# A transformer layer on eight cores: another order of its projections, and part of the up projection ahead

## The diff under test

The sample's rows are now requested on GpSimd's queue behind w_va, not on ScalarE's queue after w_ka has landed. The prompts' values are projected ahead of the sample's normalizations, and the sample's keys ("kaW") and queries ("qaO") ahead of the prompts' attention. That attention takes the first four head pairs of both prompts, then the last four; "qb", the sample's other projections, pieces of w_mod and the first "wo" are woven among its steps by number. The prompts' other "wo", their second normalization and modulation are woven into the sample's attention, with two pieces of w_mod. Five groups (LEAD) of the up projection are split: "uP" does their 512 prompt columns among the sample's attention and after it, "uO" their 258 sample columns later; "uC" does all columns of the other groups, alternating with "uO" at first. The down projection waits for each group's product at its own matmul. Buffers are laid out anew to make room; HB has three buffers for four loads. The stores of the prompts' keys wait until w_qb is in.

```diff
 PAIRS_O = [4, 5, 6, 7, 0, 1, 2, 3]
 UNITS_O = [(i, part) for i in PAIRS_O for part in (("c0", "c1", "b1", "b2") if i >= 4 else ("c0", "c1", "u1", "u2", "u3"))]
+UNITS_P = [(s, i) for h in range(2) for s in range(2) for i in range(4 * h, 4 * h + 4)]
 NUP = 16
+LEAD = 5
 
 
...
 
+def weave(steps, fill):
+
+    out = []
+    for k, st in enumerate(steps):
+        out += st + fill.pop(k, [])
+    assert not fill, fill
+    return out
+
+
 def schedule():
     s = [("ns", 0), ("ns", 1), ("tp", 0), ("ns", 2), ("tp", 1), ("ns", 3), ("tp", 2), ("tp", 3)]
     s += [("cm", 2), ("cm", 3), ("cm", 0), ("cm", 1), ("mod", 0)]
     s += [("K", t) for t in range(4)] + [("kv", t) for t in range(4)]
     for c in range(4):
         s += [("qa", c), ("KT", c)]
-    for k in range(8):
-        s += [("ns", 4 + k)] if k < 6 else []
-        s += [("V", k) if k < 4 else ("qb", k - 4)]
-        s += [("tp", 3 + k)] if 1 <= k < 7 else []
-    s += [("mod", 1)]
-
-    wp = [("qaO", c) for c in range(4)] + [("kaW", c, g) for c in range(4) for g in range(2)]
-    wp[4:4] = [("gt", 4), ("gt", 5)]
-    wp[12:12] = [("cm", 8), ("cm", 9)]
-    wp += [("qbO", c) for c in range(4)] + [("cm", 6), ("cm", 7), ("kbW", 0), ("kbW", 1), ("vbW",), ("vx",)]
-    wp += [("vaW", 0), ("vaW", 1), ("gt", 10), ("gt", 11)] + [("vaW", t) for t in range(2, 6)]
-    pa = attn(0, NUP)
-    done = 0
-    for k, st in enumerate(pa):
-        s += st
-        upto = (k + 1) * len(wp) // len(pa)
-        s += wp[done:upto]
-        done = upto
-
-    fill = [[("wo", 0, 0)], [("wo", 0, 1)], [("wo", 1, 0), ("ns", 10)], [("wo", 1, 1), ("t2", 0)],
-            [("wo", 2, 0), ("ns", 11)], [("wo", 2, 1), ("t2", 1)], [("wo", 3, 0), ("ns", 12)],
-            [("wo", 3, 1), ("t2", 2)]]
-    n = 0
-    for st in attn(NUP, NUP + len(UNITS_O)):
-        for x in st:
-            s.append(x)
-            if x[0] == "fin":
-                s += fill[n]
-                n += 1
-    s += [("ns", 13), ("t2", 3), ("m2P",)]
-    s += [("wh",), ("wo", 4, 0), ("wo", 4, 1), ("h1",), ("wo", 5, 0), ("wo", 5, 1), ("ns", 14)]
-    s += [("up", 0), ("h2",), ("ns", 15), ("t2", 4), ("up", 1), ("t2", 6), ("t2", 5), ("up", 2), ("m2O",)]
+    for t in range(4):
+        s += [("V", t), ("ns", 4 + t)]
+    s += [("tp", 4), ("ns", 8), ("tp", 5), ("ns", 9), ("tp", 6), ("tp", 7), ("tp", 8), ("tp", 9), ("mod", 1)]
+    s += [("kaW", c, g) for c in range(4) for g in range(2)] + [("qaO", c) for c in range(4)]
+
+    s += weave(attn(0, NUP), {
+        0: [("vaW", 0)], 1: [("gt", 4), ("gt", 5)], 2: [("vaW", 1)], 3: [("qb", 0)], 4: [("qb", 1)], 5: [("cm", 8)],
+        6: [("qb", 2)], 7: [("qb", 3)], 8: [("vaW", 2)], 9: [("cm", 9), ("kbW", 0)], 10: [("kbW", 1), ("qbO", 0)],
+        11: [("cm", 6), ("qbO", 1)], 12: [("vaW", 3)], 13: [("vbW",), ("vx",)], 14: [("cm", 7), ("qbO", 2)], 15: [("vaW", 4)],
+        16: [("qbO", 3), ("wo", 0, 0)], 17: [("wo", 0, 1)], 18: [("vaW", 5)]})
+    s += weave(attn(NUP, NUP + len(UNITS_O)), {
+        1: [("wo", 1, 0)], 2: [("wo", 1, 1)], 3: [("ns", 10)], 5: [("t2", 0)], 6: [("wo", 2, 0)], 7: [("wo", 2, 1)],
+        8: [("gt", 10)], 9: [("ns", 11)], 10: [("t2", 1), ("gt", 11)], 12: [("wo", 3, 0)], 13: [("wo", 3, 1)],
+        14: [("ns", 12)], 16: [("t2", 2)], 17: [("ns", 13)], 19: [("t2", 3)], 20: [("m2P",)], 22: [("uP", 0)], 26: [("uP", 1)],
+        30: [("uP", 2)], 34: [("uP", 3)], 37: [("uP", 4)], 38: [("uP", 5)]})
+    s += [("wh",), ("wo", 4, 0), ("wo", 4, 1), ("h1",), ("wo", 5, 0), ("wo", 5, 1), ("uP", 6), ("ns", 14), ("h2",), ("uP", 7), ("ns", 15)]
+    s += [("t2", 4), ("t2", 6), ("uP", 8), ("t2", 5), ("uP", 9), ("m2O",)]
+    for k in range(2 * NPAIR - 2 * LEAD):
+        s += [("uC", 2 * LEAD + k)] + ([("uO", k)] if k < 2 * LEAD else [])
+    s += [("dn", d, hf) for d in range(6) for hf in range(2)]
     return s
 
 
 SCHED = schedule()
-UP_PP = [3, 0, 1, 2]
+
+
+def up_pair(u):
+
+    k = u - 2 * LEAD
+    return k % 3 if k < 2 * LEAD else (k - 2 * LEAD) % 4
+
+
+DOWN_PP = [up_pair(40 + d % 4) for d in range(6)]
 
...
-                first = [act_norm if kc % 2 else dve_norm for kc in range(8)] + ["hW"] if st == ("qaO", 0) else None
-                ins = contract(pb[:, 0:NO], lambda kc: w[:, kc, cs], lambda kc: hT_W[:, kc, 255:513], first)
+                if k == "qbO":
+                    pe.wait_ge(l_w["qb"], "all")
+                ins = contract(pb[:, 0:NO], lambda kc: w[:, kc, cs], lambda kc: hT_W[:, kc, 255:513])
             elif k == "kaW":
                 cs, g0 = slice(st[1] * 128, (st[1] + 1) * 128), 384 * st[2]
-                ins = contract(pb[:, 0:384], lambda kc: w_s["ka"][:, kc, cs], lambda kc: hT_W[:, kc, g0:g0 + 384])
+                first = [act_norm if kc % 2 else dve_norm for kc in range(8)] + ["hW"] if st == ("kaW", 0, 0) else None
+                ins = contract(pb[:, 0:384], lambda kc: w_s["ka"][:, kc, cs], lambda kc: hT_W[:, kc, g0:g0 + 384], first)
             elif k == "kbW":
                 g0 = 127 + 257 * st[1]
...
-                if u == 0:
-                    for t in range(4):
-                        pe.wait_ge(act_ev if EV[("KT", t)] == "act" else dve_ev, ("KT", t))
-                        pe.wait_ge(act_ev if EV[("qb", t)] == "act" else dve_ev, ("qb", t))
+                for x in (("KT", 2 * s), ("KT", 2 * s + 1), ("qa", i) if i < 4 else ("qb", i - 4)):
+                    pe.wait_ge(act_ev if EV[x] == "act" else dve_ev, x)
                 for k2 in range(2):
...
 
-        def up_part(u, lo, hi):
+        def up(st):
+
+            k, u = st
             g, gv = u // 2, u % 2
-            pu = pp[UP_PP[u % 4]]
-            for kc in range(8):
-                ins = pe.e.matmul(pu[:, lo:hi], lhsT=wu[g % NWU][:, kc, gv, :], rhs=h2T[:, kc, lo:hi], start=(kc == 0), stop=(kc == 7))
-            return ins
+            b = BANKS[st][0]
+            w = wu[g % NWU]
+            pe.wait_ge(dve_norm, "h2P")
+            pe.wait_ge(l_wu[g % NWU], g)
+            if k == "uP":
+                for kc in range(8):
+                    ins = pe.e.matmul(two(ps[b]), lhsT=w[:, kc, gv, :], rhs=two(h2T[:, kc, 0:514])[:, :, 0:256], start=(kc == 0), stop=(kc == 7))
+            if k == "uC":
+                for kc in range(8):
+                    pe.e.matmul(ps[b], lhsT=w[:, kc, gv, :], rhs=h2T[:, kc, 0:512], start=(kc == 0), stop=(kc == 7))
+            if k != "uP":
+                pe.wait_ge(dve_norm, "h2O")
+                lo, dst = (512, ps[b + 1][:, 0:NH2 - 512]) if k == "uC" else (514, ps[b][:, 0:NO])
+                for kc in range(8):
+                    ins = pe.e.matmul(dst, lhsT=w[:, kc, gv, :], rhs=h2T[:, kc, lo:NH2], start=(kc == 0), stop=(kc == 7))
+            ins.then_inc(pe_up.h, pe_up.tick(st))
+
+        def down(st):
+
+            _, d, hf = st
+            if st == ("dn", 0, 0):
+                pe.wait_ge(l_wd, "all")
+            c0 = h2col(d)
+            for g in range(NPAIR):
+                pe.wait_ge(pool_a, g)
+                if g < LEAD:
+                    pe.wait_ge(pool_a, ("O", g))
+                ins = pe.e.matmul(ps[BANKS[st][0]], lhsT=aT(g)[:, c0:c0 + 128], rhs=wd[:, g, hf * 512:(hf + 1) * 512], start=(g == 0), stop=(g == NPAIR - 1))
+            ins.then_inc(pe_down.h, pe_down.tick((7 + d, hf)))
...
+        def middle(st):
+
+            k, u = st
+            g, gv = u // 2, u % 2
+            ch = g + NPAIR * gv
+            t_, pu, w = tap_views(st)
+            act.wait_ge(pe_up, st)
+            if k == "uO" and g >= 2:
+                act.wait_ge(pool_a, ("O", g - 2))
+            if k == "uO" and g < 2:
+                act.wait_ge(dve_attn, "otnH")
+            if k != "uO" and g >= 2:
+                act.wait_ge(pool_a, g - 2)
+            act.e.activation(out=t_, in_=pu, func=AF.Identity, bias=cbT[:, ch:ch + 1], scale=cwT[:, ch, 1:2]).then_inc(act_ffn.h, act_ffn.tick(("mid", st)))
+            if gv:
+                act.wait_ge(dve_ffn, ("taps", (k, u - 1)))
+                t0 = tap_views((k, u - 1))[0]
+                act.e.activation(out=t0, in_=t0, func=AF.Silu).then_inc(act_ffn.h, act_ffn.tick(("silu", k, g)))
+
...
                 dve.e.tensor_tensor(out=rows_[:, sl], in0=rows_[:, sl], in1=yt[0:p, sl], op=ALU.add).then_inc(dve_y.h, dve_y.tick(("x", y, h)))
+
+        def taps(st):
+
+            k, u = st
+            g, gv = u // 2, u % 2
+            ch = g + NPAIR * gv
+            t_, pu, w = tap_views(st)
+            t_, pu = (two(t_), two(pu)) if k == "uP" else (t_, pu)
+            n = 256 if k == "uP" else w
+            at = (lambda x, lo, hi: x[:, :, lo:hi]) if k == "uP" else (lambda x, lo, hi: x[:, lo:hi])
+            dve.wait_ge(act_ffn, ("mid", st))
+            dve.e.scalar_tensor_tensor(out=at(t_, 1, n), in0=at(pu, 0, n - 1), scalar=cwT[:, ch, 0:1], in1=at(t_, 1, n),
+                                       op0=ALU.mult, op1=ALU.add).then_inc(dve_ffn.h, dve_ffn.tick(("left", st)))
+            dve.wait_ge(dve_ffn, ("left", st))
```

(137 more changed lines are left out.)

38 lines of the change are left out of this document (19 added, 19 removed).

## The computation

```python
m = (silu(cond) @ w_mod + b_mod)              # six pieces: sh1, sc1, gt1, sh2, sc2, gt2
h = rmsnorm(x, g_mix_pre) * (1 + sc1) + sh1
qa, ka, va, qb, kb, vb = split(h @ w_in)      # a: 8 heads; b: 8 query heads on 2 key heads
# prompts: full attention over 256 tokens; their keys and values are outputs too
# sample: a: neighbourhood of 8 x 16 in the grid, with a bias; b: window of 128, rotated
#         queries and keys; both also over 256 cached tokens
x = x + gt1 * rmsnorm(concat(rmsnorm(oa, g_a), rmsnorm(ob, g_b)) @ w_out)
h = rmsnorm(x, g_ffn_pre) * (1 + sc2) + sh2
u = h @ w_up                                  # 1024 -> 5632
u = u[t-1] * w0 + u[t] * w1 + u[t+1] * w2 + b # three taps along the tokens
x = x + gt2 * rmsnorm((silu(gate) * val) @ w_down)
```

## The kernel as it stood

| | before |
|---|---|
| time, median of three runs | 475.16 us (473.93 to 476.44) |
| profiled execution: time | 473.24 us |
| profiled execution: span of the slowest core | 472.2 us |
| busy: TensorE, VectorE, ScalarE, GpSimd | 350.6, 205.4, 190.5, 104.2 us |
| mean granted TensorE clock of that core | 0.916 |
| moved by DMA | 55.24 MB, mean 117 GB/s |

### One profiled run, no edit

The page is one execution under the profiler, slowest core; times in us unless marked ns, Lnnn a source line. Parts: engine busy times, 40 slices in busy tenths (PEclk is TensorE's granted clock), DMA queues, the critical chain, the costliest instruction groups (busy, mean ns, idle before and its releaser), DMA issues.

```text
span 472.2 us, 7431 instructions; the slowest of 8 cores (464.4 to 472.2 us)
## 1 busy us (share of the span) xinstructions
PE 350.6 (74%) x2663; PEld 192.3 (41%) x2698; DVE 205.4 (43%) x346; ACT 190.5 (40%) x344; POOL 104.2 (22%) x137
## 2 busy tenths in 40 slices
PE   0130735989888649969583647999999999599994
PEld 0120322545446324424232424555555656244441
DVE  1122101453426413333425384887777777222242
ACT  4320011776645404745562322655545554131211
POOL 7000120101227401110101010465454334100000
PEclk9999976998979959987987688999999999899998
DMA  8999999982999948951525057299997000001112
GB/s 168 198 188 164 180 282 201 166 217 64 173 203 175 165 87 129 169 95 35 86 46 94 1 86 182 45 152 157 172 174 151 1 2 0 0 29 62 46 45 89
DMA packets 19684, 55.24 MB, mean 117 GB/s; under 512 B 1824, under 2 KB 8384, under 8 KB 17728
## 3 DMA queue, kind: packets, MB, share of 16 engines
q0 software_dynamic: 12976, 39.97, 52.0%
q1 hardware_dynamic: 5808, 11.65, 8.0%
q10 hardware_dynamic: 864, 3.15, 1.9%
HBM read 88.94 MB, written 5.78 MB: 201 GB/s over the span
## 4 chain that ended last, share of the span: by engine, by line
PE 61%; DMA 17%; DVE 6%; issue 5%; ACT 5%; another core or an unknown queue 3%; POOL 2%; ACTq 0%; DVEq 0%; POOLq 0%
PE pp L658 24%; PE pp L733 12%; PE pp L486 11%; DMA wka<-w_a 10%; DMA wm<-w_mod 7%; PE pp L705 4%; PE pp L650 3%; PE pp L478 2%; PE pp L605 2%; DVE junk L933 1%; DVE ytmp L965 1%; ACT PT L856 1%; PE pp L533 1%; PE pp L586 1%
## 5 line engine op out<-in xcount | busy, mean ns | idle before, releaser
L658 PE MATMUL pp<-h2T,wu 128*128 128x260 bf16 (+1 forms) x690 | 116.3, 327 | 2.9 <-DVE h2T L1103 2.0
L658 PEld LDWEIGHTS pp<-h2T,wu 128*128 128x128 bf16 x704 | 68.7, 98 | 49.5 <-issue 4.2
L908 ACT ACTIVATE ta<-pp,cst_s 128x772 f32<-128x772 f32 x44 | 43.3, 991 | 49.9 <-PE pp L658 49.9
L733 PE MATMUL pp<-wd,aT 128*128 128x512 bf16 x259 | 58.4, 386 | 5.7 <-POOL aT L1216 5.4
L1216 POOL TENSOR_TENSOR aT<-ta,ta 128x772 bf16<-128x772 f32 x22 | 40.1, 1822 | 80.3 <-DVE ta L1111 58.1
L1108 DVE SCALAR_TENSOR_TENSOR ta<-pp,cst_s,ta 128x771 f32<-128x771 f32 x44 | 44.8, 1019 | 19.7 <-ACT ta L908 19.6
L856 ACT ACTIVATE PT<-pp 128x516 bf16<-128x516 f32 (+5 forms) x52 | 41.2, 810 | 27.4 <-PE pp L570 15.4
L478 PE MATMUL pp<-identb,xn 128*128 128x128 bf16 x128 | 13.0, 263 | 49.1 <-DVE xn L938 38.7
L1111 DVE SCALAR_TENSOR_TENSOR ta<-pp,cst_s,ta 128x771 f32<-128x771 f32 x44 | 44.9, 1021 | 4.6
L733 PEld LDWEIGHTS pp<-wd,aT 128*128 128x128 bf16 x264 | 26.1, 99 | 37.8 <-issue 7.8
L1193 POOL TENSOR_TENSOR sq<-OT 128x256 bf16<-128x256 f32 (+1 forms) x24 | 14.6, 609 | 108.1 <-DVE OT L1050 108.1
(11 more groups left out here) (179 smaller groups left out, 474.1 us busy)
## 6 DMA issues: line engine op xcount, KB each, us to landing
wm<-w_mod POOLq DMA_DIRECT2D x12, 1024.0 KB, 18.4
wu<-w_up POOLq DMA_DIRECT2D x22, 512.0 KB, 8.4
wd<-w_down POOLq DMA_DIRECT2D x11, 512.0 KB, 14.9
HB<-nabias POOLq DMA_DIRECT2D x4, 580.5 KB, 13.1
xP<-xp SPq DMA_DIRECT2D x4, 512.0 KB, 13.3
xws<-xw ACTq DMA_DIRECT2D x4, 512.0 KB, 16.9
Gbc<-gsc SPq DMA_DIRECT2D x2, 1024.0 KB, 9.6
wo<-w_out POOLq DMA_DIRECT2D x1, 2048.0 KB, 20.8
```

What stands on the lines that cost most here:

```text
L658: ins = pe.e.matmul(pu[:, lo:hi], lhsT=wu[g % NWU][:, kc, gv, :], rhs=h2T[:, kc, lo:hi], start=(kc == 0), stop=(kc == 7))
L733: ins = pe.e.matmul(pd[:, hf * 512:(hf + 1) * 512], lhsT=aT[:, g, c0:c0 + 128], rhs=wd[:, g, hf * 512:(hf + 1) * 512], start=(g == 0), sto ...
L908: act.e.activation(out=ta[g % 2][gv][:], in_=pp[UP_PP[u % 4]][:, 0:NH2], func=AF.Identity, bias=cbT[:, ch:ch + 1], scale=cwT[:, ch, 1:2]). ...
```

## Expected

The prediction took TensorE to carry the kernel, waiting mostly on loads and work handed over late. Its terms 9 + 8 + 12 + 5 - 6 = 28 us saved gave 447 us, range 435 to 463.

## Timing with the edit

Run time went up by 0.99%.

The changed kernel took 480.39 us (median of four runs, 478.42 to 481.64), beside 475.8 us for the kernel before in the same comparison: a ratio of 1.0099 with a 95% interval of 1.0051 to 1.0147. It is about 1% slower, with the interval clear of 1; 447 us had been forecast.

What follows compares the result with a forecast made beforehand.

Steps and rivals of the forecast that it cites:

- 6 us charged for the extra taps: Sample's attention: ten extra rounds of taps, about 14 us VectorE and 9 us ScalarE with gating, partly idle time, cost 6 us.
- Idle time of TensorE: Early up-projection units move into a stage where TensorE is busy 29.4 of 49 us.
- 12 us out of the up projection: Up projection: ten units' worth of prompt columns go early instead of three, so 12 us leave this stage.
- 5 at the down projection: Ahead of the down projection: waiting group by group should hide the 5.4 us wait, counted as 5 us.
- 9 us from the wait for w_qa: TensorE's wait for the prompts' query weights: sample's rows requested behind w_va no longer share DMA; 9 of 12.8 us kept.
- 8 us from w_mod: Prompts' attention: spreading w_mod pieces over more steps, two into the sample's attention, saves 8 of 13 us.
- The forecast's own way to slower: Late sample rows start wide projections 10 us later, w_mod waits stay, taps cost 23 us: about 491 us; slower 0.06.

## Review

### Why the prediction was wrong

**The main cause.** The change made the kernel 1% slower because the stretch from the sample's first score product to the first full unit of the up projection grew by 28.0 us, from 108.1 to 136.1, more than the 8.0 us saved ahead of it and the 13.3 us saved behind it. Nearly all of that is the five early groups of the up projection, which lengthen the stretch by 25.3 us: with them taken out, and the rest of the change left as it was, the kernel ran in 466.3 us, 0.9821 of the time before. The other 2.7 us no run took apart.

**The step that failed: 6 us charged for the extra taps.** The forecast let the early groups' matmuls go free into idle time of TensorE, set 14 us of VectorE's and 9 us of ScalarE's work for their taps against idle time of both, and took a quarter of that as lost. Measured, the matmuls alone lengthen the stretch by 3.5 us and what follows them by 21.8 more. Half of that was not in the sum at all: between Silu and the attention's exponentials ScalarE changes its function table. The changed kernel has 12 loads of 1283 ns against 4. With the gating function of the early groups replaced by one that needs no other table, the stretch was 11.0 us shorter. The Trainium skill, in "ScalarE: Activation LUTs", section "Table sets: the hidden batching unit", asks for activations to be batched by set; the trace agrees, with eight loads for five groups whose Silu lies among Exp and Ln. The other half, 10.8 us, is the taps and the gating themselves: it lies between the kernel with the early matmuls alone and the one with everything but the table loads. Argued from the rows, and not shown for the whole of it, is how: ScalarE and VectorE take their work in the order of the list, so 0.78 us of a middle tap holds back the exponential behind it. Shown is one place: two half units of taps in front of the sample's second modulation held it back by about 4 us; behind it, they left the stretch 2.8 us shorter. For the rest of that half no run took it apart.

**What the sum did not contain: the order of the second normalization.** The forecast treated the prompts' moved output projections as the same work elsewhere. In the changed kernel's list a block's second normalization comes behind both halves of the next block's projection, and three transpositions waited 3.95, 2.27 and 4.33 us for it. Put ahead of that projection, they waited 0.19 us, nothing and 0.22, the stretch was 10.3 us shorter on the slowest core and 14.1 in the median of the eight, and the kernel ran in 466.4 us. This is a loss within the same stretch, but not shown to be a reason why the change was slower than the kernel before: there the same three transpositions waited 3.23, 3.24 and 3.23 us, for banks that the next block's projection still held. The new order had a gain of this size in reach and left it. With the early groups out and the normalizations ahead, the kernel ran in 451.4 to 452.7 us, 0.9523 of the time before.

**Idle time of TensorE: right.** That the early matmuls would fit where TensorE idles was shown by running them alone, their results unused: 13.0 us more of work, 3.5 us more of stretch.

**12 us out of the up projection, 5 at the down projection: nearly right.** Both terms were to give 17 us against the kernel before; 13.3 came. The wait ahead of the down projection fell from 5.4 to 0.9 us. What is missing is of the size of a stop that the forecast did not have: two units in turn (19 and 20) share a pair of banks, and TensorE stands for 2.72 us there; the eight matmuls behind it then take 3.55 us, where eight ahead of it took 1.89. That the up projection is 12.1 us shorter with the early groups than without (102.1 against 114.2 us) only looks like the forecast's 12: it is for ten half units, where the 12 were for seven.

**9 us from the wait for w_qa: mis-sized.** This was TensorE's wait of 12.8 us for the prompts' query weights. It went entirely, but 8.0 us came back at the sample's first steps: TensorE waits 6.1 us for banks of transposed rows and 1.9 us for their modulation, so 4.8 us were saved. The forecast feared rows that land late. No row of ScalarE's waits for a transfer there; it takes the statistics of the six row blocks one behind another from 69.68 to 83.2 us, with evictions in between, and the chain runs through them.

**8 us from w_mod: mis-sized.** In the prompts' attention two waits of 1.40 and 9.37 us for pieces of this weight replaced three of 12.7 together; 1.9 us came. The long one ends with a piece requested at 132.78 us, after w_out's 2 MB (127.22 us) on the same queue; that this is its cause was not tried.

**The forecast's own way to slower: half of it came.** It had the taps stand fully in the way with 23 us, the w_mod waits stay, and the wide projections of the sample start 10 us later. The 21.8 us behind the matmuls are close to the 23, but by luck, as half of them are table loads; the w_mod waits of the prompts' attention nearly stayed; the sample's projections started earlier, at 88.72 us and not 103.36.

### What to carry to other kernels

Idle time on the busiest engine is a place for matmuls (here 13.0 us of them cost 3.5), but what must follow them runs on engines that take their work in order and may sit in the chain (here finishing them cost 21.8 us, half of it table loads): charge that work in full until the chain shows otherwise, and count ScalarE's table changes first. Where a list orders all engines, try a step that only finishes old work (a normalization, a modulation) ahead of the step that opens new work; here that gave 10 to 14 us. Look for a new wait also in the kernel before, under another releaser, before calling it the change's doing. Cutting both spans at a few equal events shows quickly whether a change is bad or good work is hidden by one bad part.

### What the runs showed of the hardware

A change of table is 1.28 us on ScalarE in the rows, and Silu follows the load at once (244.46 + 1.28, then 245.75); the last tap ended 0.02 us before the load began. The Trainium skill, in "ScalarE: Activation LUTs", section "What ACT_TABLE_LOAD costs", gives 1283 ns and a drain of about 1380 ns with each switch. The first figure is that of the trace; of the drain these rows show nothing. Without its two switches the way from the tap to the next exponential took 1.20 us in place of 4.03, so by the measurement a switch costs 1.4 us here: the load, and a little overlap of neighbours that it prevents.

The clock added to a wait. In the changed kernel TensorE waits 4.50 us for the sample's second modulation and then runs sixteen matmuls of 258 to 260 columns in 3.45 us. With that modulation put ahead of two half units of taps it has no such wait, and the same sixteen take 1.93 us. The two windows, of the changed kernel and of the kernel with the modulation earlier (stretch and length, busy us of each engine, granted clock, DMA share, GB/s):

```profile
311.70:315.20 3.50, 3.50 (x17) 2.42 (x18) 0.55 (x1) 0.99 (x1) 0.00 (x0) 0.52 0.00 0
```

```profile
308.90:310.80 1.90, 1.90 (x18) 1.64 (x17) 0.93 (x2) 1.89 (x3) 0.05 (x1) 1.00 0.00 0
```

The granted clock was 0.52 in the one, close to the lower level of 1.2 GHz, and 1.00, the upper of 2.4 GHz, in the other. The 1.5 us between them are nearly all of the 1.6 by which the up projection was shorter there. The eight matmuls behind the stop at the change of banks are another case: 3.55 us at a granted clock of 0.53, 1.89 ahead of the stop. The early matmuls, run alone, worked the other way: with them the mean clock of the stretch was 0.87 against 0.78 without.
